# The fifth chunk of a down projection as seven block products for eight, mixed with the plain products of the last two row tiles

### What is the reference?

```python
D_MODEL, D_FF, PLE_DIM = 1024, 2816, 256
def finish_layer(h, att, cv, p, w_out, g_ffn, w_gate_up, w_down, g_ple, w_ple_gate, w_ple_proj):
    h = h + jnp.concatenate([att, cv], axis=-1) @ w_out
    u = rms_norm(h, g_ffn)
    gate, up = jnp.split(u @ w_gate_up, 2, axis=-1)
    h = h + (jax.nn.silu(gate) * up) @ w_down
    g = jax.nn.sigmoid(rms_norm(h, g_ple) @ w_ple_gate)
    return h + g * (p @ w_ple_proj)
```

### Which lines change?

The number of Strassen chunks goes from four to five. The 16 plain units of c = 4 are replaced by 14 block products (two quarters of the output tiles, 0 and 1, by seven products). They are spread over the last hidden tile's products and over the A units of c = 5, in the order of `LAST_DOWN`; the B units of c = 5 follow, each with one unit E. For the last chunk quarter 1 uses PSUM banks 0 to 3, and the A units use banks 6, 7, 2 and 3. Block products of the two quarters alternate, so each follows the eviction of the product two earlier of its own quarter (`AHEAD_OF`). GpSimd makes four more rounds of weight sums. The scaled input `pa` is made at every second unit after the first B unit instead of every one or two of three. The norm's matmul, root and inverse move to fit.

```diff
-            "w_s": dram("w_gu_sums", (4 * (FF + 12 * P), KH * P), F32),
+            "w_s": dram("w_gu_sums", (4 * (FF + 14 * P), KH * P), F32),
...
-CHUNKS = 4
+CHUNKS = 5
+LAST_DOWN = ((0, "P2"), (1, "P1"), (0, "P6"), (1, "P2"), (0, "P7"), (1, "P6"), (0, "P4"), (1, "P7"), "A", (1, "P4"), "A", "A", "A",
+             "A", "A", "A", "A", (0, "P5"), (1, "P5"), (0, "P3"), (1, "P3"))
+AHEAD_OF = {"P6": "P1", "P7": "P2", "P5": "P6", "P4": "P7", "P3": "P5"}
...
     last = KF - 1
-    us += [product("P7", last), down("A", 0, 4), product("P4", last), down("A", 1, 4), down("A", 2, 4)]
-    us += [down("A", m, 5) for m in range(3)] + [down("A", m, n) for m in range(3, KD) for n in (4, 5)]
+    us += [product("P7", last), down_product(CHUNKS - 1, 0, "P1"), product("P4", last)]
+    tiles_a = iter(range(KD))
+    us += [down("A", next(tiles_a), 5) if e == "A" else down_product(CHUNKS - 1, *e) for e in LAST_DOWN]
     for m in range(KD):
-        us += [down("B", m, 4), down("B", m, 5), projection(0, m)]
+        us += [down("B", m, 5), projection(0, m)]
...
         if j >= 4 * CHUNKS:
-            return hidden[4 * (j - 4 * CHUNKS) + 2 * blk + low]
+            return tile(8 + 4 * (j - 4 * CHUNKS) + 2 * blk + low)
...
-    bank_d = lambda q, d, e: 4 + 2 * ((d in ("P2", "P7", "P4")) != q) + e
+    bank_d = lambda c_, q, d, e: (0 if c_ == CHUNKS - 1 and q else 4) + 2 * (
+        (d in ("P2", "P7", "P4")) != (q and c_ < CHUNKS - 1)) + e
+    bank_a5 = lambda m: (6, 7, 2, 3)[m % 4]
...
-            if n == at["A", 3, 4]:
+            if n == at["D", 1, CHUNKS - 1, "P1"]:
                 sp.wait_ge(hid_lo, F0 + split_at[0, 19])
+                sp.wait_ge(u_raw, raw_at["ht4", CHUNKS - 1, 1])
                 p_load(0)
...
-            if op == "B" and (m, u["c"]) == (1, 4):
+            if n == at["D", 1, CHUNKS - 1, "P3"]:
                 root(2, 3, sa)
-            if op == "A" and (m, u["c"]) == (5, 4):
+            if (op, m) == ("A", 5):
                 p_high(0)
...
-            if op == "B" and (m, u["c"]) == (1, 4):
+            if (op, m) == ("B", 0):
                 inverse(2, sa)
...
-                if d != "P1":
-                    dve.wait_ge(left, L0 + left_at["d", u["c"], m, us[n - 1]["d"]])
+                if d in ("P2", "P4", "P5"):
+                    dve.wait_ge(left, L0 + left_at["d", u["c"], m, {"P2": "P1", "P4": "P6", "P5": "P7"}[d]])
...
-            if op == "B" and (m, u["c"]) == (0, 5):
-                pe.wait_ge(left, L0 + left_at["ua", KF - 1])
+            if n == at["D", 1, CHUNKS - 1, "P5"]:
+                evicted("A", 7)
                 norm(2, 3, 2, sa)
...
-            "pa_at": {down_b + r: k for k, r in enumerate((6, 8, 9, 11, 12, 14, 15, 17))},
+            "pa_at": {down_b + r: k for k, r in enumerate((2, 4, 6, 8, 10, 12, 14, 16))},
```

More of the change, by code:

```diff
@@ L2126, in hidden_high @@
                 if j >= 4 * CHUNKS:
-                    act.wait_ge(used, U + at["D", 1, CHUNKS - 1, DOWN[-1]] + 1)
+                    act.wait_ge(used, U + at["P6", KF - 1] + 1)
                 copy(hid_tile(j, blk, 0), xv(j) if blk else x1(j), hid_hi)
@@ L2506, in _ @@
                 d = u["d"]
-                if d != "P1":
-                    dve.wait_ge(left, L0 + left_at["d", u["c"], m, us[n - 1]["d"]])
+                if d in ("P2", "P4", "P5"):
+                    dve.wait_ge(left, L0 + left_at["d", u["c"], m, {"P2": "P1", "P4": "P6", "P5": "P7"}[d]])
                 h, odd = hb if d in ("P7", "P5", "P3") else ha, int(d in ("P6", "P7", "P5", "P4"))
                 k = 4 * m + odd
-                nc.vector.tensor_tensor(h[:, k, :], bank(bank_d(m, d, 0)), h[:, k, :], ALU.add)
-                nc.vector.tensor_tensor(h[:, k + 2, :], bank(bank_d(m, d, 1)), h[:, k + 2, :], ALU.add).then_inc(left, 1)
+                nc.vector.tensor_tensor(h[:, k, :], bank(bank_d(u["c"], m, d, 0)), h[:, k, :], ALU.add)
+                nc.vector.tensor_tensor(h[:, k + 2, :], bank(bank_d(u["c"], m, d, 1)), h[:, k + 2, :], ALU.add).then_inc(left, 1)
             if op in ("A", "B") and u["c"] == 5:
@@ L2515, in _ @@
                 dve.wait_ge(used, U + n + 1)
-                nc.vector.tensor_tensor(h[:, m, :], bank(4 + m % 4), h[:, m, :], ALU.add).then_inc(left, 1)
+                nc.vector.tensor_tensor(h[:, m, :], bank(bank_a5(m) if op == "A" else 4 + m % 4), h[:, m, :],
+                                        ALU.add).then_inc(left, 1)
             if n and us[n - 1]["op"] == "B" and us[n - 1]["c"] == 5:
@@ L2631, in _ @@
                 d, chunk = u["d"], u["c"]
-                if d in ("P1", "P2") and m:
+                if chunk == CHUNKS - 1 and m and d in ("P1", "P2"):
+                    evicted(*(("gb", KF - 1) if d == "P1" else ("ua", KF - 1)))
+                elif d in ("P1", "P2") and m:
                     evicted("d", chunk, 0, "P4" if d == "P1" else "P3")
@@ L2640, in _ @@
                 else:
-                    evicted("d", chunk, m, us[n - 2]["d"])
+                    evicted("d", chunk, m, AHEAD_OF[d])
                 tiles, name, upper = {"P1": (hb11, None, 0), "P2": (hb21, None, 2), "P3": (hb22, None, 2), "P4": (ht4, "ht4", 0),
@@ L2649, in ready @@
                             pe.wait_ge(hid_lo, F0 + split_at[int(d == "P3"), 4 * chunk + upper + k])
-                    mm = product(bank(bank_d(m, d, e)), [lambda k, v=v: v(2 * e + k) for v in w],
+                    mm = product(bank(bank_d(chunk, m, d, e)), [lambda k, v=v: v(2 * e + k) for v in w],
                                  [(tiles[2 * k], tiles[2 * k + 1]) for k in range(2)], d in ("P1", "P2", "P7"), True,
@@ L2655, in _ @@
                 blk = int(op == "B")
[L2656 to L2662, removed]
+                if m >= 4:
+                    evicted(op, m - 4)
+                elif blk:
+                    evicted(*(("A", m + 2) if m >= 2 else ("d", CHUNKS - 1, 0, "P3")))
+                else:
+                    evicted("d", CHUNKS - 1, int(m >= 2), "P4")
                 hid = [(hid_tile(4 * u["c"] + k, blk, 0), hid_tile(4 * u["c"] + k, blk, 1)) for k in range(kts)]
-                mm = product(bank(4 + m % 4), w, hid, u["c"] == 4, u["c"] == 5,
+                mm = product(bank(4 + m % 4 if blk else bank_a5(m)), w, hid, True, True,
                              (lambda k: pe.wait_ge(hid_lo, F0 + split_at[blk, 4 * u["c"] + k])) if m == 0 else None)
@@ L2671, in _ @@
                     elif m == 2:
-                        evicted("ga", KF - 1)
+                        evicted("A", 6)
                     else:
@@ L2692, in _ @@
                 if m < 2:
-                    evicted(*(("B", m + 6) if e else ("gb", KF - 2 + m)))
+                    evicted(*(("B", m + 6) if e else ("d", CHUNKS - 1, 1, "P3")))
                 else:
```

### What does the profiler show before the change?

The page is one execution under the profiler, slowest core; times in us unless marked ns, Lnnn a source line. Parts: engine busy times, 40 slices in busy tenths (PEclk is TensorE's granted clock), DMA queues, the critical chain, the costliest instruction groups (busy, mean ns, idle before and its releaser), DMA issues.

```text
span 2590.6 us, 39959 instructions
## 1 busy us (share of the span) xinstructions
PE 2570.5 (99%) x13924; PEld 2498.8 (96%) x13924; DVE 1842.5 (71%) x3385; ACT 1266.0 (49%) x2283; POOL 624.3 (24%) x701
## 2 busy tenths in 40 slices
PE   9999999999999999999999999999999999999999
PEld 8999999999999999999999999999999999999999
DVE  4555569988888888777756877889538765766557
ACT  5444368888864223443334443423446443443465
POOL 6222234121122233323323323333300011111000
PEclk9999999999999999999999999999999999999999
DMA  5667798888678998898988898899896566665676
GB/s 204 214 214 244 234 360 280 281 288 277 198 246 254 296 304 285 302 346 287 316 313 310 277 335 308 306 324 322 294 327 186 161 191 184 186 199 176 201 235 186
DMA packets 316884, 677.13 MB, mean 261 GB/s; under 512 B 37485, under 2 KB 174573, under 8 KB 316141
## 3 DMA queue, kind: packets, MB, share of 16 engines
q1 hardware_dynamic: 295324, 603.78, 70.3%
q0 software_dynamic: 21360, 70.80, 7.6%
HBM read 512.19 MB, written 164.29 MB: 261 GB/s over the span
## 4 chain that ended last, share of the span: by engine, by line
PE 86%; DVE 5%; DMA 4%; ACT 2%; issue 2%; SPq 1%; POOL 0%; DVEq 0%; ACTq 0%; POOLq 0%
PE psum L198 52%; PE psum L2575 25%; PE psum L1585 3%; PE psum L1560 2%; DMA x<-in_w_gu 1%; DVE y L3187 1%; PE psum L1547 1%; PE psum L1548 1%; DMA a_cr<-in_cache 1%; DVE wres L3140 1%; DVE ul L685 0%; DMA o_y<-c_top 0%; ACT wres L3008 0%; DMA a_room<-in_w_in 0%; DMA x<-in_w_down 0%
## 5 line engine op out<-in xcount | busy, mean ns | idle before, releaser
L198 PE MATMUL psum<-uh,wres 128*128 128x416 f32 x3936 | 1118.3, 355 | 6.8 <-DVE ul L3204 2.0
L198 PEld LDWEIGHTS psum<-uh,wres 128*128 128x128 f32 x3936 | 737.0, 188 | 20.4 <-issue 3.9
L198 PE MATMUL psum<-ul,wres 128*128 128x416 f32 x1968 | 688.0, 350 | 0.0
L3008 ACT ACTIVATE wres<-x 128x1024 fp32r<-128x1024 f32 (+2 forms) x234 | 268.6, 1148 | 637.3 <-PE psum L198 562.6
L198 PE MATMUL psum<-wres 128*128 128x416 f32 x2304 | 448.0, 352 | 1.7 <-DVE wres L3140 0.6
L198 PEld LDWEIGHTS psum<-wres 128*128 128x128 f32 x2304 | 430.2, 188 | 9.5 <-issue 2.6
L2575 PE MATMUL psum<-wres 128*128 128x416 f32 x2104 | 426.1, 351 | 0.7 <-DVE c_top L2494 0.5
L2575 PEld LDWEIGHTS psum<-wres 128*128 128x128 f32 x2104 | 393.4, 188 | 6.5 <-issue 1.5
L198 PEld LDWEIGHTS psum<-ul,wres 128*128 128x128 f32 x1968 | 370.4, 188 | 6.4 <-issue 1.4
L3187 DVE SCALAR_TENSOR_TENSOR y<-c_top,vec,y 128x416 f32<-128x416 f32 (+1 forms) x600 | 335.5, 627 | 0.8
L1741 ACT ACTIVATE wres<-c_top 128x512 fp32r<-128x512 f32 (+1 forms) x302 | 181.4, 602 | 131.8 <-PE psum L2575 49.3
(11 more groups left out here) (314 smaller groups left out, 3651.1 us busy)
## 6 DMA issues: line engine op xcount, KB each, us to landing
x<-in_w_gu SPq DMA_DIRECT2D x132, 512.0 KB, 5.2
wres<-w_gu_lo SPq DMA_DIRECT2D x88, 512.0 KB, 6.1
c_top<-w_gu_sums SPq DMA_DIRECT2D x136, 256.0 KB, 3.1
x<-in_w_down SPq DMA_DIRECT2D x48, 704.0 KB, 6.3
w_gu_sums<-c_top POOLq DMA_DIRECT2D x60, 512.0 KB, 5.8
w_gu_lo<-wres SPq DMA_DIRECT2D x44, 512.0 KB, 6.5
c_top<-in_w_gu POOLq DMA_DIRECT2D x88, 256.0 KB, 5.8
wres<-w_down_lo SPq DMA_DIRECT2D x32, 704.0 KB, 7.4
```

Source lines behind the costliest of these rows:

```text
L198: mm = nc.tensor.matmul(out, w[wp](kw), u[up](ku), start=first and n == 0 and j == 0, stop=last and n == len(kts) - 1 and j == 2)
L3008: nc.scalar.activation(whi[v % 2][:, 0:kts, :], raw[v % 2][:, 0:kts, :], ACT.Copy).then_inc(hi_done, 1)
```

### How long did it take before?

| what | value |
|---|---|
| time, median of 3 runs | 2589.0 us (2588.7 to 2592.37) |
| profiled execution | span 2590.6 us; its own time is one of the three above, 2588.7 to 2592.37 us, which the page does not name |
| TensorE (PE) busy | 2570.5 us, 99%, 13924 matmuls |
| VectorE (DVE) busy | 1842.5 us, 71% |
| ScalarE (ACT) busy | 1266.0 us, 49% |
| GpSimd (POOL) busy | 624.3 us, 24% |
| DMA | 677.13 MB, mean 261 GB/s |
| chain that ended last | PE 86%, DVE 5%, DMA 4%, ACT 2%, issue 2% |

### What was expected?

It took TensorE, busy 99% of the span, to bound the kernel, then whether the shorter units can be fed: 2589.0 - 4.5 + 3.0 = 2587.5 us, with 8 in 10 between 2584.6 and 2591.5 us.

### Faster or slower?

The changed kernel takes 2599.44 us in the median of six runs (2594.99 to 2602.24), against 2589.67 us for the kernel before in the same runs. It does 24 matmuls less (13900 for 13924) and TensorE's busy time falls from 2570.5 to 2567.7 us, yet the span grows. DVE has 50 instructions and 27.1 us of busy time more (1869.6 for 1842.5 us): among them are two evictions for each of the 14 block products and the low parts of their summed weights.

The account below looks back on a forecast made before the run.

Parts of the forecast that it names:

- The saving of 24 matmuls: Fifth chunk: 14 units of 12 matmuls instead of 16, at 0.186 us a matmul, gives 4.5 us on the path.
- Four more rounds of weight sums cost nothing: GpSimd, off the path: 17.8 us a round, ending near 1945 us, some 50 us before the pair's first reader; no cost.
- DVE has 23.1 us of work in the B tiles: B tiles: TensorE's units take 18 us instead of 36, DVE's work stays 23.1 us; 3 of 5 us overflow reach TensorE.
- The lead of 2 us: B tiles: some 2 us of lead absorbs a part of the limits from DVE, ACT's queue and loads.
- ACT's queue: Weight copies share one queue with squares waiting for DVE's evictions, and run at most three units ahead of TensorE.
- its strongest way to the other side: Late loads and DVE's backlog stall TensorE in turn, in eight A tiles as in B tiles: 4 + 5 us, giving 2593.5 us.
- The loads of 128 KB land in 3.6 us: B tiles: loads take 3.6 us against 3.4 us for three units of 1.12 us, so three raw buffers hardly suffice.

### Why was the prediction wrong?

The main cause of the measured outcome: the change takes 24 matmuls (4.5 us) off TensorE, and packs the plain down tiles so closely that two in-order queues, DVE's (VectorE) and ACT's (ScalarE), which wait for each other, become the limit there. TensorE loses about 11 us in the tiles of both row blocks (A and B), where it had lost next to nothing. Between the two norm matmuls around the B tiles, 27.0 us of matmuls take 35.9 us. With the squares of both kinds of tile, their sums and the reciprocal cut from 416 to 8 columns, and the low part of p later, those 8.9 us of loss shrink to 2.7 us, and 1.1 to 2.2 us of loss in the A tiles go as well; the kernel then runs at 1.0003 (0.9994 to 1.0012) of the time before instead of 1.0029 (1.0019 to 1.0039), with all its loads and matmuls unchanged. A second, smaller cause is the four further rounds of weight sums: with 60 rounds for 64 in that kernel (its fifth chunk then reads the sums of the fourth) the median fell by 2.9 us, and the two intervals of the ratios, 0.9994 to 1.0012 and 0.9983 to 1.0003, overlap by a little.

- The saving of 24 matmuls, 4.5 us: right in size, as far as single traces show it. With the waits and the further rounds taken away the kernel was 2.2 us under the one before from the pair's first norm on, and 2.4 us of waits were still left between the two norms.
- Four more rounds of weight sums cost nothing, since their first reader comes late: this step failed. The argument looked at who reads the sums, and not at what else their transfers meet. The forecast had them end near 1945 us; the store of the last one was issued at 1927 us in the changed kernel (1941 us with the rounds added alone, up to 1960 us in the others), on the first loads of the pair. There the loads of 256 KB of low weights took 6.4 to 7.9 us to land in the six kernels with 64 rounds, and 5.2 and 5.4 us in the two with 60. The distance between the pair's first two norm matmuls is 34.7 us in both kernels with 60 rounds and 35.3 to 38.4 us in the six with 64, 2.1 us more in the mean. With the rounds added alone the kernel took 1.0009 (0.9999 to 1.0019) of the time before, so by time alone this cost is at the edge of the noise.
- DVE has 23.1 us of work in the B tiles for TensorE's 18 us, and of the 5 us too many 3 us reach TensorE: the place and the direction were right, the term was mis-sized, and the reason given for it, a sum of busy times, was not what cost the time. TensorE lost 8.9 us there, three times as much. From the start of the reciprocal at 2490.66 us to the end of the last eviction at 2514.31 us it is 23.7 us, which looks like the forecast; but in these DVE stood 1.7 us for p's high part and 0.62 us for ACT's square at each of six tiles, and was at work for only 18.2 us, since its instructions follow each other before the listed length of the one before is over, and since a part of the last tiles' work comes behind the last eviction. So the work by itself about fits into 18 us; with the waits it does not. With DVE's sum of squares and low part merely one tile later, all of the work still in place, the tile's step fell from 2.78 to 2.21 us, under TensorE's 2.24 us, and 1.9 us came back. The lead of 2 us, which was to absorb a part, was gone before the B tiles began: ACT, which copies the weights, stood 3.6 us at the first tile's square, because the reciprocal (2.74 us) lay ahead of the eviction that it needs. The forecast did name ACT's queue, with weight copies and waiting squares in it, but gave it no price of its own. With the reciprocal short and the low part of p later, on top of the short squares, 3.3 us came back, the largest part. The Trainium skill (PSUM — Partial Sum Buffer, Engine vs sequencer instructions) says that the queues of ScalarE and VectorE are strict FIFO; the trace agrees, since no weight copy passed a waiting square.
- The A tiles: the forecast's sum had nothing for them, and only its strongest way to the other side did (4 us); they cost about 2 us in fact. The eight A tiles of 1.12 us each meet a step of 1.71 us for eviction, square and sum; with the short squares the stretch up to the norm went from 515.1 to 513.0 us. DVE's work did not merely stay, as the forecast had it: the block products brought it evictions and low parts, 27.1 us more busy time in the whole kernel, and TensorE's gaps of 0.39 and 0.43 us there ended just behind such low parts.
- The loads of 128 KB land in 3.6 us, against 3.4 us for three units, so three raw buffers hardly suffice: as the main limit this failed. With the traffic less dense (DMA share 0.50 to 0.61, for 0.73 to 0.81 before) they landed in 2.2 us. In the kernel with short squares and reciprocal TensorE waited 0.4 us for a load between 2440 and 2560 us. Late loads have a small share all the same: with DVE's order changed, TensorE's wait of 1.28 us at the last B tile ended with a copy that had itself waited 1.35 us for its load. How much of the last 2.7 us between the norms is due to loads, and how much to the steps of 2.37 us that DVE and ACT still take there, was not tried. The Trainium skill (DMA: Bandwidth & Descriptors, Latency and other measured facts) says that a lighter load on HBM makes the fixed cost of a DMA smaller; the 3.6 and 2.2 us agree with that in direction, and the low parts of `w_down`, of the same size, do not (2.5 us before, 2.8 us after).
- The forecast of 2587.5 us, with a range up to 2591.5 us and 14% for slower by over 0.2%, therefore ended on the wrong side. The way named for that side, late loads and DVE's backlog in A and B tiles, was priced at 4 + 5 us beyond the saving. The traces show 10.7 us in those tiles, 2 + 9 us and not 4 + 5, made by the waits between DVE and ACT more than by loads, and some 2 us at the pair's start, which it did not have. So it came near in size, short by about 3 us in all, with a part of its cause wrong.

The shares of 1.7, 1.1 and 3.3 us that single cuts gave back between the two norms are not independent, as each shortens one chain, and each is a difference between two single traces, in which stretches with the same instructions differ by 1 us and more. What stays open is also why the part from the gate's norm to the end is 73.7 us in all kernels with 64 rounds and 74.4 us in both with 60.

### What carries over to other kernels?

When matmuls are taken out of a stretch, its other engines keep their work and lose the time to do it: list the work per tile of each in-order queue and its round trips, not only the busy sum, and set the step from one eviction to the next against TensorE's time for the tile. A long instruction (here a reciprocal of 2.74 us) just ahead of an eviction, and weight copies in one queue with work that waits for that eviction, turn a backlog into idle TensorE. Background transfers can cost where they end up, so look at what runs there, not only at who reads them.

### What did the runs show of the hardware?

Stages with the same instructions took different times from execution to execution: the pair's first norm began between 1931.0 and 1940.8 us in eight traces at a granted clock of 0.998 to 1.000. Distances between landmarks of one trace scatter less, but not always by less than 2 us: with the same instructions of the pair, the distance from its first to its second norm was 35.3 to 38.4 us in six kernels, and that from the second to the third 515.1 to 516.1 us in three. Four DVE instructions on 128x416, listed with 0.58, 0.64, 0.59 and 0.58 us (2.39 us together), followed each other in 2.21 us. A reciprocal on 128x416 took 2.74 us and one on 128x8 took 0.19 us. Loads of 256 KB landed in 5.2 and 5.4 us, and in 6.4 to 7.9 us with GpSimd's stores among them. An idle time that the profile gives to "issue" can be a wait for another engine: TensorE's gaps of 0.39 and 0.43 us ended about 0.1 us after DVE's low parts of the weights, and were gone where these came in time.
